# The finishing stage of an RWKV-7 time mixing, with its variances kept as rows of heads

## Chip, cores and metric

The kernel runs on one core of one Trainium2 chip. The metric is the device time of one launch in microseconds (us); lower is better.

## What is computed

The program is one inference step of a two-layer decoder: 512 prompt tokens and 8 sample tokens, so T = 520 columns, with 1024 features. Layer 0 mixes by pooling and sparse attention, layer 1 by RWKV-7 time mixing; each is followed by an output projection, an MLP and a gated embedding. The change lies in the end of the time mixing, behind the scan over the tokens. There are 16 heads of 64 features:

```
o, s_fin = wkv7_scan(s_init, hs(r), hs(decay), hs(k), hs(v), kk, hs(a))
mean = jnp.mean(o, axis=-1, keepdims=True)
var = jnp.mean(jnp.square(o - mean), axis=-1, keepdims=True)
o = ((o - mean) * lax.rsqrt(var + LN_X_EPS)).reshape(n, t, d) * ln_w + ln_b
o = o + (jnp.sum(hs(r) * hs(k) * r_k, axis=-1, keepdims=True) * hs(v)).reshape(n, t, d)
y = (o * g) @ wo
```

Here g is sigmoid(xg @ g1) @ g2. All of it is float32.

## The kernel before

Activations lie with features on the partitions: a tensor of 1024 features is 8 chunks (KC = 8, index m) of 128 partitions by 520 columns, and each chunk holds two heads. The program is a list of blocks; a block names an instruction list for each engine, the engines meet at its end, and inside it they are ordered by semaphores that are written out by hand. Layer 1 runs mix_and_project, rates, chunks (the scan over 8 chunks of 64 tokens), sample_state, and then `output`, the stage that is changed. Behind it stands tail(1): the output projection (it multiplies what `output` leaves in R by the weights), MLP and embedding, in split float32 products on TensorE (line 249).

In what follows a **product** is one call of the helper `product` (line 2404): the same 128-row matrix times both halves of 260 columns of a chunk, in two banks of PSUM. It stands in the trace as four MATMUL and four LDWEIGHTS records of line 2407.

The stage `output` works chunk by chunk:

- GpSimd (POOL): R*K (line 2399), then times the column r_k (line 2400), into one of three buffers rkv; from the fourth chunk on it waits for `gated` of three chunks before.
- TensorE (PE): for each chunk four products: the sum over the heads for the mean, with a matrix headones of two 64x64 blocks of ones; the same matrix for the bonus sum r*k*r_k; the same for the sum of squares; and the gate, g2 times tg. All sums come out spread over the 64 partitions of their head. It begins when g2 has come by DMA.
- ScalarE (ACT): the squares of the centred chunk (line 2444) and the square root (line 2450).
- VectorE (DVE): centre (line 2463), bonus times V (line 2466), then for each chunk variance plus epsilon (line 2474), reciprocal (line 2477), centre and bonus of chunk m + 2, scale by ln_w and by the root (line 2484), add ln_b and the bonus (line 2486), times the gate (line 2489, read from PSUM), which counts `gated`.

On TensorE and VectorE the order is that of the program text: a wait holds up all that is behind it. The mean uses banks 0 and 1, the bonus 2 and 3, the squares 4 and 5, the gate 6 and 7, each with a single buffer.

Two older stages already have rows of heads, and are of use for reading prices. project_in of layer 0 sums squares with to_rows (128 rows by 20 columns, line 713), adds an epsilon (line 755) and takes a reciprocal (line 757) and a root (line 747) on 20 partitions, and spreads the result with from_rows (20 rows by 128 columns, line 724); VectorE reads it at line 761. The stage rates does the same for keys (lines 1820, 1862, 1880, 1843), VectorE multiplies at line 1883 and GpSimd at line 1812. sample_state, just before `output`, has products of 512 columns (line 2317).

Of the kernel before, what the change touches and what calls it, by code (L numbers as in the profile page):

```python
# [17 lines left out]
ALU = mybir.AluOpType  # L18
# [117 lines left out]
def build(nc, a, o):  # L136

    with ExitStack() as top:
        sb = lambda ctx, name, shape, dt=F32: ctx.enter_context(nc.sbuf_tensor(name, shape, dt))
        sem = lambda name: top.enter_context(nc.semaphore(name))  # L140
# [1507 lines left out]
        def layer1():  # L1648
            with ExitStack() as c0:
                R = full  # L1650
                with ExitStack() as c1:
# [11 lines left out]
                    output(R, K, V, L, A, tg)  # L1663
# [701 lines left out]
        def output(R, K, V, O, B, tg):  # L2365

            with ExitStack() as ctx:
                g2 = sb(ctx, "g2", [128, D])
                csq = sb(ctx, "csq", [128, 3, T])
                rkv = sb(ctx, "rkv", [128, 3, T])  # L2370
                rs = sb(ctx, "rs", [128, 2, T])
                rk_step = sem("rk_step")
                rk_ready = sem("rk_ready")
                mean_done = sem("mean_done")
                bonus_done = sem("bonus_done")
                var_done = sem("var_done")
                og_done = sem("og_done")
                centred = sem("centred")
                csq_ready = sem("csq_ready")
                bonus_ready = sem("bonus_ready")  # L2380
                var_read = sem("var_read")
                n_var = sem("n_var")
                n_root = sem("n_root")
                gated = sem("gated")
                state["stage"] += 16
                landed = state["stage"]
                with nc.Block(no_gpsimd_drain=True) as block:
                    @block.sync
                    def _(sp):
                        sp.dma_start(g2[:, :], a["rwkv_g2"]).then_inc(stage_in, 16)  # L2390

                    @block.gpsimd
                    def _(pool):
                        step = Chain(pool, rk_step, "rk")
                        for m in range(KC):
                            if m >= 3:
                                pool.wait_ge(gated, m - 2)
                            x = rkv[:, m % 3, :]
                            step(pool.tensor_tensor(x, R[:, m, :], K[:, m, :], ALU.mult))
                            pool.tensor_tensor(x, x, vec[:, V_RK + m:V_RK + m + 1].to_broadcast([128, T]), ALU.mult)\  # L2400
                                .then_inc(rk_ready, 1)

                    @block.tensor
                    def _(pe):
                        def product(bank, w, x, done):
                            for hf in range(2):
                                mm = pe.matmul(P[:, bank + hf, 0:HT], w, x[:, hf * HT:(hf + 1) * HT],
                                               start=True, stop=True)
                            mm.then_inc(done, 1)

                        def mean(m):
                            if m:
                                pe.wait_ge(centred, m)
                            product(0, headones[:, :], O[:, m, :], mean_done)

                        def bonus(m):
# [3 lines left out]
                            product(2, headones[:, :], rkv[:, m % 3, :], bonus_done)  # L2420

                        pe.wait_ge(stage_in, landed)
                        for m in range(2):
                            mean(m)
                            bonus(m)
                        for m in range(KC):
                            pe.wait_ge(csq_ready, m + 1)
                            if m:
                                pe.wait_ge(var_read, m)
                            product(4, headones[:, :], csq[:, m % 3, :], var_done)  # L2430
                            if m + 2 < KC:
                                mean(m + 2)
                                bonus(m + 2)
                            if m:
                                pe.wait_ge(gated, m)
                            product(6, g2[:, m * 128:(m + 1) * 128], tg[:, :], og_done)

                    @block.scalar
                    def _(act):
                        def square(m):  # L2440
                            act.wait_ge(centred, m + 1)
                            if m >= 3:
                                act.wait_ge(var_done, m - 2)
                            act.activation(csq[:, m % 3, :], O[:, m, :], ACT.Square).then_inc(csq_ready, 1)

                        square(0)
                        square(1)
                        for m in range(KC):
                            act.wait_ge(n_var, m + 1)
                            act.activation(rs[:, m % 2, :], rs[:, m % 2, :], ACT.Sqrt).then_inc(n_root, 1)  # L2450
                            if m + 2 < KC:
                                square(m + 2)

                    @block.vector
                    def _(dve):
# [4 lines left out]
                        def centre(m):  # L2460
                            x = O[:, m, :]
                            dve.wait_ge(mean_done, m + 1)
                            dve.scalar_tensor_tensor(out=halves(x), in0=sums(0), scalar=-1.0 / HD, in1=halves(x),
                                                     op0=ALU.mult, op1=ALU.add).then_inc(centred, 1)
                            dve.wait_ge(bonus_done, m + 1)
                            dve.tensor_tensor(halves(rkv[:, m % 3, :]), halves(V[:, m, :]), sums(2), ALU.mult)\
# [155 lines left out]
```

## Time and profile before

| | us |
|---|---|
| three runs: median (lowest to highest) | 2191.14 (2186.61 to 2192.37) |
| the profiled execution, own time | 2192.04 |
| its span, first to last instruction | 2190.2 |
| busy in the span: TensorE, VectorE, ScalarE, GpSimd | 1953.3, 865.6, 644.8, 708.6 |
| mean granted TensorE clock, as a share of 2.4 GHz | 0.918 |

The stage `output` takes the stretch from 1625.2 to 1697 us of the span. In the views of the trace a line of the timeline has the start, the duration and the engine, then line, operation, and written tile <- read tiles, and in brackets the idle time before it and what ended that. Times are us, means of groups ns. A granted clock of 1.00 is 2.4 GHz, 0.50 is 1.2 GHz; a figure between is a stretch with both. Ends of matmuls are modelled, and a busy TensorE may be one that streams little.

### The profile page before, as it was taken

The numbers are of one execution on the slowest core, as the hardware profiler recorded it, in microseconds if no ns is written. First come the engines' busy times: TensorE is split into PE (matmuls) and PEld (weight loads), VectorE is DVE, ScalarE is ACT, GpSimd is POOL, SyncE is SP. The second block draws the span as 40 slices with busy tenths as digits, with TensorE's granted clock in tenths as the row PEclk, the third lists the DMA queues.
The fourth block names the chain that finished last, engine by engine and source line by source line (L and its number), as shares of the span: only waits on it lengthen the run. The fifth ranks groups of instructions, "written<-read, shape, count | busy, mean of one in ns | idle before, by whom it ended". The sixth has DMA issues, their size and how long they took to land. (4 is left out here: it accounts for less than half of the span.)

```text
span 2190.2 us, 50130 instructions
## 1 busy us (share of the span) xinstructions
PE 1953.3 (89%) x22715; PEld 1783.5 (81%) x22715; DVE 865.6 (40%) x1193; ACT 644.8 (29%) x1019; POOL 708.6 (32%) x320
## 2 busy tenths in 40 slices
PE   6997796999999999996888869999655999999998
PEld 5995574669999999993887649999323999999998
DVE  2004347755420242427122145654589542024242
ACT  3221344664331332231222212222001433133221
POOL 2410003553344344321222123333532344434432
PEclk9996897999999999997888659999877999999999
DMA  7203961242442222221110000000210232222210
GB/s 214 69 1 112 334 212 59 89 165 97 154 183 98 96 97 95 79 78 38 58 59 20 14 11 4 4 4 4 102 48 0 97 106 88 87 97 96 88 69 40
DMA packets 51870, 184.37 MB, mean 84 GB/s; under 512 B 15238, under 2 KB 25378, under 8 KB 37450
## 3 DMA queue, kind: packets, MB, share of 16 engines
q1 hardware_dynamic: 51658, 181.16, 24.2%
q8 instruction: 179, 2.93, 0.5%
q14 instruction: 33, 0.27, 0.0%
HBM read 173.28 MB, written 16.25 MB: 87 GB/s over the span
## 5 line engine op out<-in xcount | busy, mean ns | idle before, releaser
L293 POOL TENSOR_TENSOR ws_t<-ring,ws_t 128x2048 fp32r<-128x2048 f32 x80 | 368.3, 4603 | 597.0 <-ACT ws_t L266 597.0
L249 PE MATMUL P<-hidh,ws_t 128*128 128x260 f32 x2688 | 436.0, 284 | 10.3 <-DVE hidl L306 10.3
L249 PE MATMUL P<-uh,ws_t 128*128 128x260 f32 x2560 | 417.4, 284 | 6.2 <-DVE ul L362 6.2
L249 PEld LDWEIGHTS P<-hidh,ws_t 128*128 128x128 f32 x2688 | 371.8, 190 | 11.1 <-issue 11.1
L249 PEld LDWEIGHTS P<-uh,ws_t 128*128 128x128 f32 x2560 | 354.7, 190 | 7.3 <-DVE ul L362 6.8
L249 PE MATMUL P<-hidl,ws_t 128*128 128x260 f32 x1344 | 271.7, 284 | 0.0
L249 PE MATMUL P<-ul,ws_t 128*128 128x260 f32 x1280 | 258.5, 284 | 0.0
L266 ACT ACTIVATE ws_t<-ring 128x2048 fp32r<-128x2048 f32 x80 | 152.8, 1910 | 286.4 <-PE P L249 286.4
L249 PEld LDWEIGHTS P<-hidl,ws_t 128*128 128x128 f32 x1344 | 208.0, 189 | 0.0
L249 PEld LDWEIGHTS P<-ul,ws_t 128*128 128x128 f32 x1280 | 197.7, 189 | 0.0
L249 PE MATMUL P<-xmh,ws_mix 128*128 128x260 f32 x768 | 144.1, 308 | 26.5 <-DVE xml L306 26.5
L521 DVE TENSOR_TENSOR h<-h,P 128x520 f32<-128x520 f32 x48 | 33.4, 697 | 337.4 <-PE P L249 337.4
L249 PEld LDWEIGHTS P<-xmh,ws_mix 128*128 128x128 f32 x768 | 119.3, 209 | 33.4 <-issue 18.2
L1528 POOL TENSOR_SCALAR S_<-S_,st_ 128x512 f32<-128x512 f32 (+3 forms) x72 | 81.3, 1146 | 189.6 <-DVE st_ L1573 189.6
L544 DVE SCALAR_TENSOR_TENSOR act<-P,rstd 128x520 f32<-128x520 f32 x64 | 44.8, 700 | 213.5 <-PE P L249 212.1
L293 POOL TENSOR_TENSOR ws_mix<-ring,ws_mix 128x2048 fp32r<-128x2048 f32 x12 | 54.7, 4562 | 188.7 <-ACT ws_mix L266 188.7
L2160 POOL TENSOR_TENSOR ring<-G,level 128x512 f32<-128x512 f32 x48 | 69.6, 1450 | 142.1 <-DVE ring L2240 90.5
L249 PE MATMUL P<-xh_in,ws_in 128*128 128x260 f32 x640 | 105.2, 286 | 8.0 <-DVE xl_in L306 8.0
L493 ACT ACTIVATE sqr<-act 128x520 f32<-128x520 f32 x64 | 40.8, 638 | 217.8 <-DVE act L544 217.8
L306 DVE TENSOR_TENSOR hidl<-sqr,hidh 128x520 fp32r<-128x520 f32 x64 | 101.3, 1583 | 4.1 <-ACT hidh L302 4.1
L249 PEld LDWEIGHTS P<-xh_in,ws_in 128*128 128x128 f32 x640 | 89.5, 192 | 8.7 <-issue 8.1
L249 PE MATMUL P<-xml,ws_mix 128*128 128x260 f32 x384 | 83.9, 303 | 0.0
(347 smaller groups left out, 2999.5 us busy)
## 6 DMA issues: line engine op xcount, KB each, us to landing
ring<-in_weights SPq DMA_DIRECT2D x104, 1024.0 KB, 4.9
ring<-in_rows SPq DMA_DIRECT2D x32, 384.0 KB, 4.5
raw<-in_rows SPq DMA_DIRECT2D x32, 384.0 KB, 4.8
ring<-in_cv_slc SPq DMA_DIRECT2D x64, 128.0 KB, 2.2
full<-in_win_k SPq DMA_DIRECT2D x8, 512.0 KB, 4.0
ring<-in_win_v SPq DMA_DIRECT2D x8, 512.0 KB, 4.2
out_win_k<-in_win_k SPq DMA_DIRECT2D x8, 512.0 KB, 5.9
out_win_v<-in_win_v SPq DMA_DIRECT2D x8, 512.0 KB, 6.6
```

The source lines that it names most:

```text
L249: mm = pe.matmul(P[:, n // 2 % 2 * 4 + 2 * m + hf, 0:HT], w, xs[:, i * nk + k, hf * HT:(hf + 1) * HT], start=first_k and w is wh and xs is xh,
L266: act.activation(ws[:, u % 2, 0, :], ring[:, u % RING, :], ACT.Copy).then_inc(whead_ready, 1)
L293: pool.tensor_tensor(ws[:, u % 2, 1, :], ring[:, u % RING, :], ws[:, u % 2, 0, :].bitcast(F32), ALU.subtract).then_inc(wsplit_ready, 1)
L306: dve.tensor_tensor(dst, src, xh.bitcast(F32), ALU.subtract).then_inc(xsplit_ready, 1)
L493: act.activation(sqr[:, m % 2, :], act_[:, m % 2, :], ACT.Square).then_inc(hid_squared, 1)
L521: dve.tensor_tensor(hv, hv, tile(t + m), ALU.add).then_inc(tile_free, 1)
L544: dve.scalar_tensor_tensor(out=halves(act_[:, m % 2, :]), in0=tile(t + m), scalar=0.0, in1=halves(rstd[:, :]), op0=ALU.max, op1=ALU.mult)\
L1528: mm = pool.tensor_scalar(x, x, st[:, w % SB, 4 + j:5 + j], None, ALU.mult)
L2160: pool.tensor_tensor(XL[:, e % 2, :, :], G[:, c % 2, 0, :, 0, :], level[:, lv, :].unsqueeze(1).to_broadcast([128, KC, CH]), ALU.mult).then ...
```

## The change

Semaphores of layer 0 are allocated apart and are cleared and freed by GpSimd ahead of tail(0). In `output`, the product r_k goes into the matrix: ScalarE makes eight matrices rkones, headones times r_k. The squares of each centred chunk, scaled by 1/64, are summed into 20 rows of heads (16 of them used) with to_rows, all eight chunks into one pair of banks; one add of the epsilon, one reciprocal and one root on these rows follow. from_rows spreads them back (`factor`). VectorE scales out of PSUM, GpSimd adds the bonus, and VectorE adds ln_b and multiplies by the gate in one instruction. Means and factors have two pairs of banks in turn, and so have the gates, of which one is the bonus's. R*K and the squares have eight chunks of their own (N_ and A are free by then). The buffers and semaphores are declared ahead of the block; three DMAs, each with a semaphore of its own, bring to_rows, from_rows and g2.

```diff
@@ -137,7 +137,16 @@
 
     with ExitStack() as top:
         sb = lambda ctx, name, shape, dt=F32: ctx.enter_context(nc.sbuf_tensor(name, shape, dt))
-        sem = lambda name: top.enter_context(nc.semaphore(name))
+        layer0_sems = []
+        in_layer0 = []
+
+        def sem(name):
+
+            if not in_layer0:
+                return top.enter_context(nc.semaphore(name))
+            layer0_sems.append(nc.alloc_semaphore(name=name))
+            return layer0_sems[-1]
+
...
-                    output(R, K, V, L, A, tg)
+                    output(R, K, V, L, A, N_, tg)
...
                 with nc.Block(no_gpsimd_drain=True) as block:
                     @block.sync
                     def _(sp):
-                        sp.dma_start(g2[:, :], a["rwkv_g2"]).then_inc(stage_in, 16)
+                        for i, (dst, src) in enumerate(((to_rows[:, :, :], "to_rows"), (from_rows[:, :, :], "from_rows"),
+                                                        (g2[:, :], "rwkv_g2"))):
+                            sp.dma_start(dst, a[src]).then_inc(const_in[i], 16)
 
                     @block.gpsimd
                     def _(pool):
-                        step = Chain(pool, rk_step, "rk")
                         for m in range(KC):
-                            if m >= 3:
-                                pool.wait_ge(gated, m - 2)
-                            x = rkv[:, m % 3, :]
-                            step(pool.tensor_tensor(x, R[:, m, :], K[:, m, :], ALU.mult))
-                            pool.tensor_tensor(x, x, vec[:, V_RK + m:V_RK + m + 1].to_broadcast([128, T]), ALU.mult)\
-                                .then_inc(rk_ready, 1)
+                            pool.tensor_tensor(KV[:, m, :], R[:, m, :], K[:, m, :], ALU.mult).then_inc(rk_ready, 1)
+                        for m in range(KC):
+                            pool.wait_ge(scaled, m + 1)
+                            pool.wait_ge(bonus_ready, m + 1)
+                            pool.tensor_tensor(O[:, m, :], O[:, m, :], KV[:, m, :], ALU.add).then_inc(added, 1)
 
                     @block.tensor
                     def _(pe):
-                        def product(bank, w, x, done):
+                        def product(bank, w, x, start=True, stop=True, rows=128):
                             for hf in range(2):
-                                mm = pe.matmul(P[:, bank + hf, 0:HT], w, x[:, hf * HT:(hf + 1) * HT],
-                                               start=True, stop=True)
-                            mm.then_inc(done, 1)
+                                mm = pe.matmul(P[0:rows, bank + hf, 0:HT], w, x[:, hf * HT:(hf + 1) * HT],
+                                               start=start, stop=stop)
+                            return mm
 
                         def mean(m):
-                            if m:
-                                pe.wait_ge(centred, m)
-                            product(0, headones[:, :], O[:, m, :], mean_done)
+                            if m >= 2:
+                                pe.wait_ge(centred, m - 1)
+                            product((0, 2)[m % 2], headones[:, :], O[:, m, :]).then_inc(mean_done, 1)
 
                         def bonus(m):
                             pe.wait_ge(rk_ready, m + 1)
                             if m:
                                 pe.wait_ge(bonus_ready, m)
-                            product(2, headones[:, :], rkv[:, m % 3, :], bonus_done)
-
-                        pe.wait_ge(stage_in, landed)
-                        for m in range(2):
-                            mean(m)
-                            bonus(m)
+                            product(6, rkones[:, m, :], KV[:, m, :]).then_inc(bonus_done, 1)
+
+                        def row_sums(m):
+                            pe.wait_ge(csq_ready, m + 1)
+                            mm = product(4, to_rows[:, m, :], SQ[:, m, :], m == 0, m == KC - 1, HROWS)
+                            if m == KC - 1:
+                                mm.then_inc(rows_done, 1)
+
+                        def factor(m):
+                            if m >= 2:
+                                pe.wait_ge(scaled, m - 1)
+                            product((0, 2)[m % 2], from_rows[:, m, :], rows[:, :]).then_inc(factor_done, 1)
+
+                        def gate(m):
+                            if m >= 2:
+                                pe.wait_ge(gated, m - 1)
+                            product((4, 6)[m % 2], g2[:, m * 128:(m + 1) * 128], tg[:, :]).then_inc(og_done, 1)
+
+                        mean(0)
+                        mean(1)
+                        pe.wait_ge(const_in[0], 16)
+                        pe.wait_ge(rkones_ready, KC)
                         for m in range(KC):
-                            pe.wait_ge(csq_ready, m + 1)
-                            if m:
-                                pe.wait_ge(var_read, m)
-                            product(4, headones[:, :], csq[:, m % 3, :], var_done)
                             if m + 2 < KC:
                                 mean(m + 2)
-                                bonus(m + 2)
-                            if m:
-                                pe.wait_ge(gated, m)
-                            product(6, g2[:, m * 128:(m + 1) * 128], tg[:, :], og_done)
+                            if m == 0:
+                                bonus(0)
+                            row_sums(m)
+                        for m in range(1, KC):
+                            bonus(m)
+                        pe.wait_ge(const_in[1], 16)
+                        pe.wait_ge(const_in[2], 16)
+                        pe.wait_ge(rows_read, 1)
+                        gate(0)
+                        pe.wait_ge(centred, KC)
+                        pe.wait_ge(rows_root, 1)
+                        factor(0)
+                        factor(1)
+                        pe.wait_ge(bonus_ready, KC)
+                        gate(1)
+                        for m in range(2, KC):
+                            factor(m)
+                            gate(m)
 
                     @block.scalar
                     def _(act):
-                        def square(m):
+                        for m in range(KC):
+                            act.activation(rkones[:, m, :], headones[:, :], ACT.Copy, scale=vec[:, V_RK + m:V_RK + m + 1])\
+                               .then_inc(rkones_ready, 1)
+                        for m in range(KC):
                             act.wait_ge(centred, m + 1)
-                            if m >= 3:
-                                act.wait_ge(var_done, m - 2)
-                            act.activation(csq[:, m % 3, :], O[:, m, :], ACT.Square).then_inc(csq_ready, 1)
-
-                        square(0)
-                        square(1)
-                        for m in range(KC):
-                            act.wait_ge(n_var, m + 1)
-                            act.activation(rs[:, m % 2, :], rs[:, m % 2, :], ACT.Sqrt).then_inc(n_root, 1)
-                            if m + 2 < KC:
-                                square(m + 2)
+                            act.activation(SQ[:, m, :], O[:, m, :], ACT.Square, scale=HD ** -0.5).then_inc(csq_ready, 1)
+                        act.wait_ge(rows_inv, 1)
+                        act.activation(rows[:, :], rows[:, :], ACT.Sqrt).then_inc(rows_root, 1)
 
                     @block.vector
...
                         def centre(m):
-                            x = O[:, m, :]
                             dve.wait_ge(mean_done, m + 1)
-                            dve.scalar_tensor_tensor(out=halves(x), in0=sums(0), scalar=-1.0 / HD, in1=halves(x),
+                            x = halves(O[:, m, :])
+                            dve.scalar_tensor_tensor(out=x, in0=sums((0, 2)[m % 2]), scalar=-1.0 / HD, in1=x,
                                                      op0=ALU.mult, op1=ALU.add).then_inc(centred, 1)
+
+                        def bonus(m):
                             dve.wait_ge(bonus_done, m + 1)
-                            dve.tensor_tensor(halves(rkv[:, m % 3, :]), halves(V[:, m, :]), sums(2), ALU.mult)\
+                            dve.tensor_tensor(halves(KV[:, m, :]), halves(V[:, m, :]), sums(6), ALU.mult)\
                                .then_inc(bonus_ready, 1)
 
-                        centre(0)
-                        centre(1)
+                        def scale(m):
+                            dve.wait_ge(factor_done, m + 1)
+                            x = halves(O[:, m, :])
+                            dve.scalar_tensor_tensor(out=x, in0=x, scalar=col(V_LNW, m), in1=sums((0, 2)[m % 2]),
+                                                     op0=ALU.mult, op1=ALU.mult).then_inc(scaled, 1)
+
+                        def gate(m):
+                            dve.wait_ge(added, m + 1)
+                            dve.wait_ge(og_done, m + 1)
+                            dve.scalar_tensor_tensor(out=halves(R[:, m, :]), in0=halves(O[:, m, :]), scalar=col(V_LNB, m),
+                                                     in1=sums((4, 6)[m % 2]), op0=ALU.add, op1=ALU.mult)\
+                               .then_inc(gated, 1)
+
                         for m in range(KC):
-                            r = rs[:, m % 2, :]
-                            dve.wait_ge(var_done, m + 1)
-                            dve.tensor_scalar(halves(r), sums(4), 1.0 / HD, 64e-5, ALU.mult, ALU.add)\
-                               .then_inc(var_read, 1)
-                            dve.wait_ge(var_read, m + 1)
-                            dve.reciprocal(r, r).then_inc(n_var, 1)
+                            centre(m)
+                        bonus(0)
+                        bonus(1)
+                        dve.wait_ge(centred, KC)
+                        dve.wait_ge(rows_done, 1)
+                        dve.tensor_scalar(halves(rows[:, :]), P[0:HROWS, 4:6, 0:HT], 64e-5, None, ALU.add)\
+                           .then_inc(rows_read, 1)
+                        dve.wait_ge(rows_read, 1)
+                        dve.reciprocal(rows[:, :], rows[:, :]).then_inc(rows_inv, 1)
+                        for m in range(2, KC):
+                            bonus(m)
+                        scale(0)
+                        scale(1)
+                        for m in range(KC):
                             if m + 2 < KC:
-                                centre(m + 2)
-                            x = O[:, m, :]
-                            dve.wait_ge(n_root, m + 1)
-                            dve.wait_ge(centred, m + 1)
-                            dve.wait_ge(bonus_ready, m + 1)
-                            step(dve.scalar_tensor_tensor(out=x, in0=x, scalar=col(V_LNW, m), in1=r,
-                                                          op0=ALU.mult, op1=ALU.mult))
-                            step(dve.scalar_tensor_tensor(out=x, in0=x, scalar=col(V_LNB, m), in1=rkv[:, m % 3, :],
-                                                          op0=ALU.add, op1=ALU.add))
-                            dve.wait_ge(og_done, m + 1)
-                            dve.tensor_tensor(halves(R[:, m, :]), halves(x), sums(6), ALU.mult).then_inc(gated, 1)
+                                scale(m + 2)
+                            gate(m)

...
+        in_layer0.append(True)
         layer0()
+        in_layer0.clear()
+        nc.clear_and_free_semaphores(layer0_sems)
         tail(0, U_OUT)
```

## Rows read from the trace of the kernel before

**Rows 1.** The page, busy time of the engines over the whole span

```profile
PE 1953.3 (89%) x22715; PEld 1783.5 (81%) x22715; DVE 865.6 (40%) x1193; ACT 644.8 (29%) x1019; POOL 708.6 (32%) x320
```

**Rows 2.** Timeline of the stage: start, duration, engine, line, tiles

```profile
1625.27 1.28 POOL L2399 TENSOR_TENSOR rkv<-full,K 128x520 f32<-128x520 f32 x1 [20.30 <-POOLq L2299]
...
1628.84 2.10 PE L2407 MATMUL P<-L,headones 128*128 128x260 f32 x4 [14.82 <-DMA g<-in_rwkv_g]
...
1636.94 0.85 PEld L2407 LDWEIGHTS P<-rkv,headones 128*128 128x128 f32 x4
...
1637.82 0.85 PEld L2407 LDWEIGHTS P<-tg,g 128*128 128x128 f32 x4
...
1646.51 2.10 PE L2407 MATMUL P<-rkv,headones 128*128 128x260 f32 x4 [4.14 <-POOL rkv L2400]
...
1654.09 1.14 PE L2407 MATMUL P<-rkv,headones 128*128 128x260 f32 x4 [1.14 <-POOL rkv L2400]
...
1696.17 0.69 DVE L2489 TENSOR_TENSOR full<-L,P 128x520 f32<-128x520 f32 x1
1697.24 0.63 ACT L277 ACTIVATE ws_t<-ring 128x512 fp32r<-128x512 f32 x1 [2.69 <-PEq L2387]
```

**Rows 3.** Groups of the stage by line and shape: busy us, mean ns, idle before

```profile
L2477 DVE RECIPROCAL rs<-rs 128x520 f32<-128x520 f32 x8 | 27.2, 3403 | 0.3
...
L2486 DVE SCALAR_TENSOR_TENSOR L<-L,vec,rkv 128x520 f32<-128x520 f32 x8 | 6.1, 760 | 0.3
...
L2474 DVE TENSOR_SCALAR rs<-P 128x520 f32<-128x520 f32 x8 | 5.5, 694 | 1.3 <-PE P L2407 1.3
L2466 DVE TENSOR_TENSOR rkv<-V,P 128x520 f32<-128x520 f32 x8 | 5.5, 691 | 1.8 <-PE P L2407 1.5
L2463 DVE SCALAR_TENSOR_TENSOR L<-P,L 128x520 f32<-128x520 f32 x8 | 5.2, 652 | 7.3 <-PE P L2407 7.3
```

**Rows 4.** Stretches of the stage: busy PE, PEld, DVE, ACT, POOL; granted clock; DMA

```profile
1634.00:1636.00 2.00, 2.00 (x8) 1.65 (x8) 1.09 (x2) 0.81 (x2) 0.00 (x0) 0.78 0.00 0
...
1646.50:1651.90 5.40, 5.39 (x13) 4.23 (x14) 4.89 (x6) 1.19 (x2) 0.28 (x1) 0.50 0.00 0
...
1674.00:1676.00 2.00, 0.00 (x0) 0.00 (x0) 1.97 (x3) 0.00 (x0) 1.28 (x1) 0.96 0.00 0
1676.00:1678.00 2.00, 0.89 (x2) 0.80 (x3) 2.00 (x1) 0.00 (x0) 1.05 (x1) 0.50 0.00 0
```

**Rows 5.** Timeline of project_in of layer 0: reciprocal of the rows, then two reads

```profile
171.82 3.39 DVE L757 RECIPROCAL ring<-ring 20x520 f32<-20x520 f32 x1
...
178.07 0.76 DVE L761 SCALAR_TENSOR_TENSOR Z<-Z,qg,P 128x520 f32<-128x520 f32 x1 [2.85 <-PE P L724]
179.81 0.76 DVE L761 SCALAR_TENSOR_TENSOR Z<-Z,qg,P 128x520 f32<-128x520 f32 x1 [0.98 <-PE P L724]
```

**Rows 6.** Stretches: to_rows products (164), from_rows products (176), dense with gaps (1036), sample_state (1595)

```profile
164.00:170.00 6.00, 6.00 (x29) 2.13 (x27) 0.00 (x0) 4.45 (x8) 0.00 (x0) 1.00 0.00 0
176.00:193.60 17.60, 17.60 (x40) 13.05 (x40) 6.80 (x9) 0.00 (x0) 0.00 (x0) 0.50 0.00 0
...
1036.00:1048.00 12.00, 9.57 (x36) 7.79 (x35) 8.16 (x12) 3.18 (x5) 0.00 (x0) 0.50 0.01 1
1595.00:1613.00 18.00, 13.51 (x26) 3.68 (x26) 17.03 (x26) 0.00 (x0) 9.97 (x7) 1.00 0.00 1
```

**Rows 7.** Groups from 1275 to 1291.6 us, GpSimd beside VectorE

```profile
L1812 POOL TENSOR_TENSOR A<-A,N_ 128x520 f32<-128x520 f32 x8 | 10.2, 1278 | 51.8 <-DVE N_ L1883 51.8
L1883 DVE TENSOR_TENSOR N_<-N_,P 128x520 f32<-128x520 f32 x8 | 5.6, 695 | 9.5 <-PE P L1843 9.5
```

**Rows 8.** Groups of the page: VectorE with two operands in SBUF beside GpSimd's line 293

```profile
L306 DVE TENSOR_TENSOR hidl<-sqr,hidh 128x520 fp32r<-128x520 f32 x64 | 101.3, 1583 | 4.1 <-ACT hidh L302 4.1
```

**Rows 9.** Covers of small edits: a ScalarE copy (group), GpSimd's start in tail(0) (timeline)

```profile
L2119 ACT ACTIVATE Y<-P 128x128 f32<-128x128 f32 x50 | 14.0, 280 | 74.7 <-PE P L1988 74.1
...
500.15 4.61 POOL L293 TENSOR_TENSOR ws_t<-ring,ws_t 128x2048 fp32r<-128x2048 f32 x1 [15.42 <-ACT ws_t L266]
```

More of the change, by code:

```diff
@@ L2363, in _, with output @@
                         step(dve.tensor_copy(L[:, :, SEQ:T].rearrange("p n s -> p s n"), sa[:, :, :]))
-        def output(R, K, V, O, B, tg):
+        def output(R, K, V, O, SQ, KV, tg):
             with ExitStack() as ctx:
                 g2 = sb(ctx, "g2", [128, D])
[L2369 to L2372, printed above, removed]
+                rkones = sb(ctx, "rkones", [128, KC, 128])
+                to_rows = sb(ctx, "to_rows3", [128, 10, HROWS])
+                from_rows = sb(ctx, "from_rows3", [HROWS, 10, 128])
+                rows = sb(ctx, "rows3", [HROWS, T])
+                const_in = [sem(f"o_const_in{i}") for i in range(3)]
                 rk_ready = sem("rk_ready")
+                rkones_ready = sem("rkones_ready")
                 mean_done = sem("mean_done")
-                bonus_done = sem("bonus_done")
-                var_done = sem("var_done")
-                og_done = sem("og_done")
                 centred = sem("centred")
                 csq_ready = sem("csq_ready")
+                rows_done = sem("o_rows_done")
+                rows_read = sem("o_rows_read")
+                rows_inv = sem("o_rows_inv")
+                rows_root = sem("o_rows_root")
+                bonus_done = sem("bonus_done")
                 bonus_ready = sem("bonus_ready")
-                var_read = sem("var_read")
-                n_var = sem("n_var")
-                n_root = sem("n_root")
+                factor_done = sem("factor_done")
+                scaled = sem("o_scaled")
+                added = sem("o_added")
+                og_done = sem("og_done")
                 gated = sem("gated")
-                state["stage"] += 16
-                landed = state["stage"]
                 with nc.Block(no_gpsimd_drain=True) as block:
```

## The prediction, made before the changed kernel was run

> **What bounds the kernel now.** I read the page first: over the whole span TensorE is busy 89% and VectorE 40% [rows 1], so most of the kernel is a matmul problem. That average says nothing of this stage, so the timeline comes next. Stage `output` begins at 1625.25 us with GpSimd's first product and ends with the last gate product on VectorE at 1696.86; ScalarE opens tail(1) 0.4 us later [rows 2]. tail(1) can't begin before, so the stage's 71.6 us lie wholly in the time, and a microsecond saved in it is one saved in the whole. The groups by line show what fills it: VectorE. Eight reciprocals of 128x520 are 27.2 us, and every VectorE group but the centring (7.3 us, most of it at the start) has been idle under 2 us [rows 3]. A reader should see here a stage bound by VectorE with TensorE running in bursts: its granted clock lies at 0.50 while products of 1646.5 to 1651.9 run, reaches 1.00 only after a long stretch of them, and is back at 0.50 by 1676 after an idle stretch [rows 4]. That has cost nothing so far, because VectorE was the later one.
>
> **What the change takes from VectorE.** Seven of eight reciprocals (7 x 3.40), seven of eight variance reads (7 x 0.69), and the adds of line 2486 (8 x 0.76): 23.8 + 4.9 + 6.1 = 34.8 us [rows 3]. If VectorE stayed the bound, the stage would take about 37 us. It doesn't: the new order makes VectorE and TensorE wait for each other, and TensorE has 40 products instead of 32. So I follow the path through both.
>
> **Prices of a product.** At the high clock products that follow each other start 0.88 us apart (1636.94 to 1637.82); one that starts after a wait takes 1.14 [rows 2]. At the low clock one after a wait takes 2.10 [rows 2], and the from_rows products of layer 0, back to back, feed VectorE every 1.73 to 1.74 us (178.07 to 179.81) [rows 5]. A hand-over costs about 0.05. VectorE: centre 0.65, bonus 0.69 [rows 3], reciprocal on 20 partitions 3.39 and a scale that reads PSUM 0.76 [rows 5]; the add on the rows I take at 0.69, the price of the 128-partition one [rows 3]. Gate and scale are both taken at 0.76.
>
> **The path, in stretches.** First the start. Means no longer wait for g2; TensorE can begin at 1625.25 and not at 1628.84 [rows 2].
> - A, to the end of bonus(1)'s product: 18 products on TensorE (8 means, 8 row sums, 2 bonuses), none of which waits long, as two others lie between each centred chunk and its row sum. The first 3 run cold, since the clock was 0.50 for some 6 us after products began at 1628.84 (0.78 in the slice from 1634) [rows 2, 4]. 3 x 1.73 + 15 x 0.88 + 0.3 for the end of the last = 18.7.
> - B: bonus(1) 0.69, add 0.69, reciprocal 3.39, bonus(2) 0.69 = 5.4 on VectorE. Sum 24.1. TensorE has only bonus(2)'s product to do and is then idle 3.6 us.
> - C: bonuses 3 to 7 share one pair of banks. TensorE's bonus(m) waits for VectorE to have read bonus(m-1), so each turn is a product after a wait plus a multiply: 2.10 + 0.69 + 0.09 = 2.88 cold, 1.92 warm; times five 14.4, or 9.6.
> - D: gate(0), factor(0), factor(1), gate(1), factor(2) behind bonus(7)'s product, then scale(2) and gate(0) on VectorE: 5 x 1.73 - 0.7 + 1.5 = 9.5 cold, 5.2 warm.
> - E: a ring. TensorE's gate(m+2) waits until VectorE has done gate(m), factor(m+3) stands behind it, VectorE's scale(m+3) needs that, and gate(m+1) stands behind scale(m+3). Five turns of 2.10 + 1.73 + 1.52 + 0.08 = 5.43 cold, 1.14 + 0.88 + 1.60 = 3.62 warm: 27.2 or 18.1.
> - F: the last gate product and multiply, 2.9 or 2.0.
>
> All warm behind A: 18.7 + 5.4 + 9.6 + 5.2 + 18.1 + 2.0 = 59.0, a gain of 12.6. All cold behind A: 18.7 + 5.4 + 14.4 + 9.5 + 27.2 + 2.9 = 78.1, a loss of 6.5. So the clock decides the sign.
>
> **Which clock.** Four rows bear on it [rows 6]. Products with to_rows (128 rows of the array, 20 columns) ran at 1.00: stretch A can warm up. Products with from_rows (20 rows) ran without a gap for 17.6 us, TensorE 100% busy, and stayed at 0.50. Dense full products with gaps, busy 9.57 of 12 us, stayed at 0.50 too. But a TensorE already warm kept 1.00 with gaps, busy 13.51 of 18 us, and all of that with 128 rows. Stretch B's idle 3.6 us should bring the clock down, as one did before 1676 [rows 4]. C, busy 2.1 of 2.9, should stay down like the stretch from 1036. In D six products run back to back, three of them of 128 rows, and there the clock may rise. In E half of the work is from_rows, and the other half has gaps: I take it that a raised clock is lost after the first turn or two. The forecast is therefore cold in C and E with one warm stretch: D at 6.4 and one turn of E at 3.6, which gives 78.1 - 3.1 - 1.8 = 73.2, or 1.6 more than before.
>
> The Trainium skill, "TensorE: Matmul & The Clock Gate", Part 1, says that the clock follows how busy TensorE has been, and its advice is only to leave no long idle gaps; it does not tell narrow products from full ones. By that rule the row with from_rows would have stood at 1.00; it stood at 0.50 for 17.6 us [rows 6].
>
> **What I cost at nothing.** The rkones matrices are eight copies of 128x128 on ScalarE, 0.28 each by the nearest row [rows 9]: 2.2 us, under the first two means (3.5 us). If they were twice as long, mean(2) would wait 1 us. The to_rows DMA is the first of three; g2 took 3.6 us from the stage's start to the first product [rows 2], and the two cold means cover 3.5, so between 0 and 1 us. from_rows and g2, queued behind it on SP, are needed over 20 us later. R*K on GpSimd, eight of 1.28, is done in 10.3 us, long before bonus(1). ScalarE's squares (0.64) run beside A; its table load for the root falls into the reciprocal. GpSimd's adds take 1.28 and were not slowed beside a VectorE that reads PSUM [rows 7]; scale(m+1) is done a whole turn before add(m+1) is needed, so 1.28 of 3.6 or 5.4 is covered. The clearing of layer 0's semaphores stands on GpSimd ahead of tail(0), where it waited 15.4 us for its first split [rows 9]: nothing, and if uncovered a few instructions.
>
> **Rivals.**
> 1. TensorE stays at 1.2 GHz from the reciprocal to the end: 78.1, 2198.5 us. This is the slower one. Place: stretch D. It decides if the six products there do not raise the clock. For: half of them are from_rows, and before them C runs with gaps. Against: in this stage 5 to 6 us of products did raise it. Chance 0.2.
> 2. The clock, once raised in D, holds through E: 18.7 + 5.4 + 14.4 + 6.4 + 18.1 + 2.0 = 65.0, 2185.4 us. For: sample_state held 1.00 with gaps. Against: it had no narrow products. Chance 0.13.
> 3. TensorE counts as busy whatever the rows, and the idle 3.6 us is too short to drop the clock: 59.0, 2179.4 us. For: only the idle stretch of rows 4 tells of a drop. Against: rows 6. Chance 0.13. [...]
> 4. GpSimd's adds and VectorE hinder each other. Beside GpSimd's line 293 a VectorE subtraction with both operands in SBUF took 1.58 [rows 8], against 0.69 to 0.76 otherwise. With 16 scale and gate instructions 0.8 longer the stage is 13 longer, 2206. Against: these read PSUM, like line 1883, which took 0.695 [rows 7]. Chance 0.04.
>
> **How the numbers follow.** The sum is made against the profiled execution: 2192.04 + 1.6 = 2193.6 us. That execution lies 0.9 above the median of the three runs, 2191.14, whose spread is 5.8. The forecast has a chance of 0.5, with a range of its own of 2190 to 2196. To hold 8 in 10 the range has to take in rival 1 with a microsecond for the DMA and the copies (2199.5) and rival 2 (2185.4) with part of the way to rival 3: 2181 to 2199.5. A measurement of this kernel tells 0.3%, 6.6 us, from no change. Slower by more: half of rival 1, which lies on that edge, and rival 4, 0.14. Faster: rival 3 and half of rival 2, 0.2. The rest is the same, 0.66.
>
> **What would show it right or wrong.** In the profile of the changed kernel: VectorE's busy time down by some 35 us while the stage shrinks by far less. VectorE idle in front of the bonus multiplies waiting for TensorE (right if 2.1 us each, wrong if 1.1), and in the ring in front of each scale, with turns of 5.4 us cold or 3.6 warm. TensorE waiting for VectorE's gate in front of each gate product. The granted clock: 1.00 in most of A, 0.50 in C, one raised stretch in D, 0.50 in E. A clock of 1.00 through E makes the forecast wrong on the fast side; a GpSimd add much above 1.3 us or a stage longer than 80 us on the slow side.

## The result, and the profile after

The changed kernel takes 2202.14 us (median of 5 runs, 2200.61 to 2205.61), the kernel before 2191.14 in the same rounds (2186.61 to 2195.8). The ratio is 1.0052, interval 1.0033 to 1.0070: slower by 11.0 us. The profiled execution took 2200.61 us, with a span of 2198.8.

The busy line of the page, to be held against [rows 1]:

```profile
PE 1974.5 (90%) x22747; PEld 1787.5 (81%) x22747; DVE 834.8 (38%) x1171; ACT 643.1 (29%) x1020; POOL 709.4 (32%) x320
```

VectorE has lost 31 us of work, TensorE has gained 21. The groups of the stage (busy, mean ns, idle before and what ended it) answer to [rows 3]; the lines are those of the changed kernel: 2507 scale, 2513 gate, 2501 bonus, 2496 centre:

```profile
L2507 DVE SCALAR_TENSOR_TENSOR L<-L,vec,P 128x520 f32<-128x520 f32 x8 | 6.0, 755 | 28.5 <-PE P L2419 28.5
L2513 DVE SCALAR_TENSOR_TENSOR full<-L,vec,P 128x520 f32<-128x520 f32 x8 | 5.9, 751 | 1.6 <-PE P L2419 1.6
L2496 DVE SCALAR_TENSOR_TENSOR L<-P,L 128x520 f32<-128x520 f32 x8 | 5.6, 700 | 12.3 <-PE P L2419 12.3
L2501 DVE TENSOR_TENSOR N_<-V,P 128x520 f32<-128x520 f32 x8 | 5.5, 686 | 13.8 <-PE P L2419 13.8
...
L2526 DVE RECIPROCAL rows<-rows 20x520 f32<-20x520 f32 x1 | 3.4, 3392 | 0.0
```

The reciprocals are gone, 27.2 us to 3.4, and in their place VectorE is idle for 28.5 + 13.8 + 12.3 us in front of scales, bonuses and centres, every time waiting for TensorE. The timeline shows the stage's ends, a turn of stretch A, the reciprocal, one bonus turn and one turn of the ring:

```profile
1623.32 0.33 SPq L2404 DMA_DIRECT2D to_rows<-in_to_rows  x1
...
1633.78 0.70 DVE L2496 SCALAR_TENSOR_TENSOR L<-P,L 128x520 f32<-128x520 f32 x1 [1.36 <-PE P L2419]
...
1635.84 0.70 DVE L2496 SCALAR_TENSOR_TENSOR L<-P,L 128x520 f32<-128x520 f32 x1 [1.36 <-PE P L2419]
...
1645.09 3.39 DVE L2526 RECIPROCAL rows<-rows 20x520 f32<-20x520 f32 x1
...
1649.18 2.07 PE L2419 MATMUL P<-N_,rkones 128*128 128x260 f32 x4 [3.46 <-DVE N_ L2501]
1651.30 0.70 DVE L2501 TENSOR_TENSOR N_<-V,P 128x520 f32<-128x520 f32 x1 [2.26 <-PE P L2419]
1652.14 2.07 PE L2419 MATMUL P<-N_,rkones 128*128 128x260 f32 x4 [0.88 <-DVE N_ L2501]
...
1678.31 0.76 DVE L2507 SCALAR_TENSOR_TENSOR L<-L,vec,P 128x520 f32<-128x520 f32 x1 [4.22 <-PE P L2419]
1678.98 0.75 DVE L2513 SCALAR_TENSOR_TENSOR full<-L,vec,P 128x520 f32<-128x520 f32 x1
1679.78 2.10 PE L2419 MATMUL P<-tg,g 128*128 128x260 f32 x4 [1.52 <-DVE full L2513]
1681.81 2.10 PE L2419 MATMUL P<-rows,from_rows 20*128 20x260 f32 x4
1683.95 0.76 DVE L2507 SCALAR_TENSOR_TENSOR L<-L,vec,P 128x520 f32<-128x520 f32 x1 [4.22 <-PE P L2419]
...
1704.57 0.76 DVE L2513 SCALAR_TENSOR_TENSOR full<-L,vec,P 128x520 f32<-128x520 f32 x1 [1.60 <-PE P L2419]
1705.70 0.63 ACT L286 ACTIVATE ws_t<-ring 128x512 fp32r<-128x512 f32 x1 [56.55 <-PEq L2399]
```

From 1623.3 to the end of the last gate at 1705.33 are 82.0 us, against 71.6 before: 10.4 us. Behind it both kernels take the same (493.5 and 493.3 us to the end of the span), ahead of it this execution was 1.9 shorter. A turn of the ring is 5.64 us (1678.31 to 1683.95), a bonus turn 2.96, a turn of mean and row sum in A 2.06 (1633.78 to 1635.84). The granted clock, by stretches of the path as the prediction cut them (columns as in [rows 4]):

```profile
1629.00:1644.00 15.00, 14.73 (x59) 6.96 (x57) 4.82 (x8) 5.10 (x7) 4.34 (x4) 1.00 0.00 1
1644.00:1649.20 5.20, 1.13 (x5) 0.72 (x5) 5.00 (x4) 0.64 (x1) 0.00 (x0) 0.98 0.00 0
1649.20:1663.00 13.80, 10.28 (x21) 6.30 (x22) 2.79 (x4) 0.00 (x0) 0.00 (x0) 0.50 0.00 1
1663.00:1674.00 11.00, 9.62 (x21) 5.70 (x19) 3.54 (x5) 0.00 (x0) 3.06 (x3) 0.50 0.00 0
1674.00:1705.40 31.40, 22.75 (x44) 12.85 (x44) 8.62 (x13) 0.00 (x0) 7.19 (x6) 0.50 0.00 0
```

1.00 in stretch A; then, from the end of the reciprocal until the stage ends, 0.50 without a break. The six products of D, from bonus(7) to factor(2), have no pause between them, and the clock does not move:

```profile
1661.00:1672.60 11.60, 11.60 (x24) 7.32 (x24) 2.20 (x3) 0.00 (x0) 2.56 (x2) 0.50 0.01 1
```

### The profile page after: what moved, and what is told of

Same layout as the page of the kernel before. It is cut to its first block and busy times, and to the rows that moved or that the text cites. A ratio compares the mean times of both kernels' runs of the same rounds, so it can differ in the third digit from the quotient of the medians.

```text
span 2198.8 us, 50169 instructions
## 1 busy us (share of the span) xinstructions
PE 1974.5 (90%) x22747; PEld 1787.5 (81%) x22747; DVE 834.8 (38%) x1171; ACT 643.1 (29%) x1020; POOL 709.4 (32%) x320
```

## The experiments

Below, the stage is the time from the first DMA issue to the end of the last gate in each profile: 71.6 us before, 82.0 after. Ratios are against the kernel before, timed in the same rounds.

**1. The changed kernel again**, no edit.

> The changed kernel once more, beside the others. If the low clock from the reciprocal to the end belongs to the order of its work and not to one execution, the profile shows 0.50 in C, D and E again, ring turns of 5.64 us and a stage of 81 to 84 us. If the clock can rise in D by chance, a stage of 72 to 78.

2203.08 us, ratio 1.0052 (1.0035 to 1.0069), stage 81.8; the clock was 0.50 in every slice of 2 us from 1654 to the end at 1710. The low clock belongs to the kernel and not to one execution of it.

**2. Fillers in the bonus turns.**

```diff
+                        def fill(n):
+                            for i in range(n):
+                                pe.matmul(P[:, 0, 0:252], headones[:, :], K[:, i % KC, 0:252], start=True, stop=True)
                         def bonus(m):
                             pe.wait_ge(rk_ready, m + 1)
+                            if m >= 3:
+                                if m == 3:
+                                    pe.wait_ge(centred, KC)
+                                fill(7 if m == 3 else 1)
                             if m:
```

> Filler matmuls (7 of 252 columns before bonus 3, 1 before each of bonus 4 to 7, result thrown away) keep TensorE occupied where it waits for VectorE. Theory 1 (the idle stretch under the reciprocal drops the clock, and narrow from_rows products with waits can't hold it): clock 1.00 up to stretch D, bonus turns of about 2.0 us instead of 2.95, and 0.50 again after one to three turns of the ring; stage 70 to 75 us instead of 82.0. Theory 2 (narrow products count like full ones, only the idle stretch matters): clock 1.00 to the end, ring turns of 3.8 us, stage about 62. Theory 3 (the clock is not what costs): fillers only add work, stage 82 or more.

2189.93 us, ratio 0.9999 (0.9986 to 1.0012), stage 72.5. The windows, and VectorE's turns in C:

```profile
1644.00:1656.00 12.00, 10.27 (x41) 7.16 (x41) 4.46 (x7) 0.34 (x1) 0.02 (x1) 1.00 0.01 1
1660.00:1690.00 30.00, 22.24 (x44) 12.85 (x44) 7.91 (x12) 0.00 (x0) 7.24 (x6) 0.50 0.00 0
```

```profile
1645.46 0.70 DVE L2509 TENSOR_TENSOR N_<-V,P 128x520 f32<-128x520 f32 x1 [1.24 <-PE P L2419]
1647.39 0.70 DVE L2509 TENSOR_TENSOR N_<-V,P 128x520 f32<-128x520 f32 x1 [1.24 <-PE P L2419]
```

With more work on TensorE the stage is 9.5 us shorter. A bonus turn is 1.93 us at 1.00, and most of stretch D is fast too. But the clock was lost inside D, sooner than I had expected, before the ring began with its first gate product at 1660.18. TensorE had no pause before it fell; it was running factors and gates in turn (the first factor at 1653.96):

```profile
1652.00:1657.40 5.40, 5.39 (x22) 3.90 (x23) 2.21 (x3) 0.00 (x0) 1.42 (x2) 1.00 0.00 0
1657.40:1658.60 1.20, 1.20 (x4) 0.43 (x2) 0.00 (x0) 0.00 (x0) 1.10 (x1) 0.52 0.00 0
```

The ring's turns are 5.64 again. The idle reciprocal is one cause of the low clock, and it is not the only one.

**3. Factors on all 128 rows.** from_rows and the rows are padded with zeros.

```diff
-                from_rows = sb(ctx, "from_rows3", [HROWS, 10, 128])
-                rows = sb(ctx, "rows3", [HROWS, T])
+                from_rows = sb(ctx, "from_rows3", [128, 10, 128])
+                wide = sb(ctx, "rows3", [128, T])
+                rows = wide[0:HROWS, :]
...
-                            product((0, 2)[m % 2], from_rows[:, m, :], rows[:, :]).then_inc(factor_done, 1)
+                            product((0, 2)[m % 2], from_rows[:, m, :], wide[:, :]).then_inc(factor_done, 1)
...
+                        dve.memset(wide[:, :], 0.0).then_inc(rows_zero, 1)
```

> from_rows and the rows are padded with zeros to 128 partitions, so that a factor product uses all 128 rows of the array; the same count of products, the same order. Theory 1 (narrow products keep the clock down in D): bonus turns stay at 2.95 us and 0.50, the clock rises inside D or in the first turns of the ring; factors follow gates 1.73 us apart instead of 2.03 while cold; stage 66 to 70 us if the clock then holds, 75 if it falls again in the ring. Theory 2 (the waits in the ring keep the clock down, width has no part): 0.50 to the end, ring turns 5.3 instead of 5.64, stage about 80.

2184.52 us, ratio 0.9977 (0.9962 to 0.9992), stage 67.2, that is 14.8 less than the changed kernel. TensorE's timeline through D, then two windows:

```profile
1659.87 2.07 PE L2423 MATMUL P<-N_,rkones 128*128 128x260 f32 x4 [0.88 <-DVE N_ L2505]
1661.73 1.94 PE L2423 MATMUL P<-tg,g 128*128 128x260 f32 x4
1663.47 2.76 PE L2423 MATMUL P<-rows,from_rows 128*128 128x260 f32 x8
1666.07 1.04 PE L2423 MATMUL P<-tg,g 128*128 128x260 f32 x4
1666.94 1.04 PE L2423 MATMUL P<-rows,from_rows 128*128 128x260 f32 x4
1669.50 1.14 PE L2423 MATMUL P<-tg,g 128*128 128x260 f32 x4 [1.52 <-DVE full L2517]
```

```profile
1650.00:1662.00 12.00, 8.48 (x18) 5.31 (x18) 2.81 (x5) 0.00 (x0) 0.00 (x0) 0.50 0.01 1
1666.00:1688.00 22.00, 12.90 (x54) 9.23 (x52) 10.10 (x15) 0.00 (x0) 10.24 (x8) 1.00 0.00 0
```

The same order, the same waits, the same number of products; only rows of zeros are multiplied in addition. C is cold as before, the clock rises inside D (products of 1.04 from 1666), and the ring then holds 1.00 with turns of 3.54 us, although TensorE is busy only 12.90 of 22 us in it. In the changed kernel it was busy 22.75 of 31.4 us and stayed at 0.50. So neither the waits nor the share of busy time explains the difference; what the edit changes on TensorE is the rows of the array that the factors use. It also takes away the change of shape between gate and factor, and that is not what held the clock: factors alone, with no other product between them, stood at 0.50 [rows 6], and full products in turn with row sums of 20 columns run at 1.00 in stretch A.

**4. Both**, fillers and wide factors; the edits of 2 and 3.

> The fillers of e1_fill_bonus and the padded factors of e2_wide_factor together: no wait is taken away, only the clock is held. Theory 1: clock 1.00 from A to the end, bonus turns 2.0 us, ring turns 3.54 as in e2_wide_factor; stage 59 to 61 us, the 59.0 of the all-warm sum. If the stage stays above 64, something besides clock, waits and widths is missing from the sum.

2179.2 us, ratio 0.9940 (0.9924 to 0.9957), stage 60.6:

```profile
1635.60:1689.50 53.90, 41.21 (x166) 26.57 (x165) 24.28 (x31) 5.37 (x8) 13.51 (x11) 1.00 0.00 0
```

TensorE came into stretch D at 1.00 as in experiment 2, and with wide factors the clock did not fall. Not one wait was taken away, and the stage is 21.4 us shorter than the changed kernel's, 11.0 shorter than before. With the clock held (and no change of width at the factors) the change would have been a gain.

**5. The order in the ring.**

```diff
-                        for m in range(2, KC):
-                            factor(m)
-                            gate(m)
+                        factor(2)
+                        for m in range(2, KC):
+                            if m + 1 < KC:
+                                factor(m + 1)
+                            gate(m)
```

> On TensorE factor(m+1) is issued ahead of gate(m), nothing else. Theory 1 (the ring gate(m), gate(m+2), factor(m+3), scale(m+3), gate(m+1) makes TensorE and VectorE take turns): VectorE's wait before each scale goes, a turn is two products only, 4.1 us cold or 2.1 warm instead of 5.64; stage 66 to 72 us. Theory 2 (the clock alone decides, the ring is covered): TensorE is the bound either way and the stage stays within 2 us of 82.0.

2192.86 us, ratio 1.0015 (1.0003 to 1.0027), stage 71.6:

```profile
1682.20 0.76 DVE L2509 SCALAR_TENSOR_TENSOR L<-L,vec,P 128x520 f32<-128x520 f32 x1 [2.64 <-PE P L2419]
1682.88 0.75 DVE L2515 SCALAR_TENSOR_TENSOR full<-L,vec,P 128x520 f32<-128x520 f32 x1
1686.26 0.75 DVE L2509 SCALAR_TENSOR_TENSOR L<-L,vec,P 128x520 f32<-128x520 f32 x1 [2.64 <-PE P L2419]
```

A turn is 4.06 us: two cold products back to back and nothing else. Swapping two instructions brings the stage back to the 71.6 us of before (the whole kernel is still 0.15% above it), and TensorE stays the bound, cold. Theory 2 of the expectation falls.

**6. Three pairs of banks for the bonuses.** TensorE's bonus(m) waits for bonus_ready of m - 3 and not of m - 1:

```diff
                             if m:
-                                pe.wait_ge(bonus_ready, m)
-                            product(6, rkones[:, m, :], KV[:, m, :]).then_inc(bonus_done, 1)
+                            if m == 1:
+                                pe.wait_ge(centred, KC)
+                            if m >= 3:
+                                pe.wait_ge(bonus_ready, m - 2)
+                            product((6, 0, 2)[m % 3], rkones[:, m, :], KV[:, m, :]).then_inc(bonus_done, 1)
```

VectorE reads the same banks, and factor(0) waits for the last bonus.

> The bonuses use three pairs of banks in turn (6, 0, 2) instead of one. TensorE then runs ahead into the reciprocal's 3.4 us with two more products and needs no wait for VectorE in most bonus turns. Theory 1: stretch C goes from 14.7 us to 4 to 9 us, and where TensorE keeps busy under the reciprocal the clock may hold into D; stage 62 to 71 us. Theory 2 (bonus turns are bound by something else than the single bank pair): C stays at about 14 us and the stage at about 81.

2182.89 us, ratio 0.9971 (0.9953 to 0.9989), stage 67.7. The last bonus is read 5.8 us after the end of the reciprocal (1648.40 to 1654.20) and not 15.3; the clock fell behind the idle stretch under the reciprocal all the same (0.50 in the slice from 1650), but rose again while the products of the bonuses ran without long waits (0.97 in the slice from 1652, 1.00 in those from 1654 and 1656). It was lost once more behind the factors of D, before the ring's first gate product at 1659.94 (0.74 in the slice from 1658, 0.50 from 1660, turns of 5.64).

**7. 5 and 6 together.**

> Three pairs of banks for the bonuses and factor(m+1) ahead of gate(m), together; factors still narrow. Theory 1: both gains add, 82.0 - 14.3 (bank pairs alone) - 10.4 (order alone) = 57 us if the clock falls in the ring as it did in each of them, down to 49 if TensorE, busier now, holds it. Rival (one gain hides the other, since either alone leaves TensorE bound at 1.2 GHz): 65 or more.

2174.53 us, ratio 0.9935 (0.9911 to 0.9958), stage 58.4. The gains add: 82.0 - 10.4 - 14.3 = 57.3. And one window settles what waits have to do with it:

```profile
1664.00:1684.00 20.00, 19.75 (x40) 11.81 (x40) 7.97 (x12) 0.00 (x0) 7.30 (x6) 0.50 0.00 0
```

TensorE is busy 19.75 of 20 us, gates and narrow factors in turn, and stands at 0.50.

**8. 7 with wide factors.**

> e10_rings_wide_both without the padded to_rows: banks in turn, order, 128-row factors. Theory 1: the row sums at 20 columns cost the turns of A 2.06 us instead of 1.75, seven times 0.3, so the stage is 1.5 to 2.5 us longer than the 44.1 of e10_rings_wide_both unless the clock rises earlier; 45 to 47 us. Rival (the switch costs nothing on the path): 44.

2168.68 us, ratio 0.9886 (0.9860 to 0.9911), stage 47.8, 0.8 above the range. The widths are in it as expected; what I had left out is that the clock fell once more behind the reciprocal, to rise again 3.4 us later. The pause before it was not longer than that of experiment 11, where the clock stayed at 1.00. Here the twelve records of bonus products behind the pause, first in this run, then in experiment 11:

```profile
1651.75 4.55 PE L2423 MATMUL P<-N_,rkones 128*128 128x260 f32 x12 [2.83 <-DVE N_ L2508]
```

```profile
1648.50 2.87 PE L2425 MATMUL P<-N_,rkones 128*128 128x260 f32 x12 [2.83 <-DVE N_ L2510]
```

With one profile of each, why the same pause cost the clock in one and not in the other stays open.

**9. to_rows padded to 128 columns**, alone in the changed kernel.

```diff
-                to_rows = sb(ctx, "to_rows3", [128, 10, HROWS])
+                to_rows = sb(ctx, "to_rows3", [128, 10, 128])
...
-                            mm = product(4, to_rows[:, m, :], SQ[:, m, :], m == 0, m == KC - 1, HROWS)
+                            mm = product(4, to_rows[:, m, :], SQ[:, m, :], m == 0, m == KC - 1, 128)
```

> Only to_rows is padded with zeros to 128 columns, so that the row sums write 128 partitions. Theory 1 (products of two widths after each other cost TensorE some 0.15 us a switch at the high clock): the turns of stretch A fall from 2.06 to 1.76 us, the reciprocal starts 1.7 to 1.9 us earlier after the stage's start, C, D and E unchanged, stage 80. Rival (the 2.06 come from VectorE's or ScalarE's hand-overs): turns stay at 2.06 us, stage 82.

2203.39 us, ratio 1.0070 (1.0047 to 1.0094), stage 83.0 where I had expected 80. The turns of A did fall from 2.06 to 1.75 us:

```profile
1639.59 0.70 DVE L2498 SCALAR_TENSOR_TENSOR L<-P,L 128x520 f32<-128x520 f32 x1 [1.05 <-PE P L2421]
1641.34 0.70 DVE L2498 SCALAR_TENSOR_TENSOR L<-P,L 128x520 f32<-128x520 f32 x1 [1.05 <-PE P L2421]
```

but the padded matrix is a DMA of 640 KB that takes 4.8 us to land, and TensorE stood still for it:

```profile
1630.06 2.10 PE L2421 MATMUL P<-L,headones 128*128 128x260 f32 x4 [1.01 <-DMA to_rows<-in_to_rows]
```

The clock rose only at about 1634.6, nine us into the stage (0.61 in the slice from 1633), against five us in the changed kernel; that the pause delayed it is likely and not shown. So the price of a switch of width is shown by the turns; the edit alone gained nothing.

**10. The adds on VectorE.** GpSimd's second loop goes, and in front of each gate stands

```diff
+                            dve.wait_ge(scaled, m + 1)
+                            dve.wait_ge(bonus_ready, m + 1)
+                            dve.tensor_tensor(O[:, m, :], O[:, m, :], KV[:, m, :], ALU.add).then_inc(added, 1)
```

> The bonus is added by VectorE in front of each gate instead of by GpSimd. Theory 1 (GpSimd's adds are off the path, VectorE's own are on the ring): each ring turn grows by 0.7 to 0.8 us to 6.4, stage 86 to 87. Rival (GpSimd's 1.28 us adds hold up the ring): turns fall below 5.64, stage under 82.

2209.45 us, ratio 1.0093 (1.0069 to 1.0118), stage 86.7; turns of 6.38 us (1685.68 to 1692.06):

```profile
1685.68 0.76 DVE L2503 SCALAR_TENSOR_TENSOR L<-L,vec,P 128x520 f32<-128x520 f32 x1 [4.22 <-PE P L2415]
...
1692.06 0.76 DVE L2503 SCALAR_TENSOR_TENSOR L<-L,vec,P 128x520 f32<-128x520 f32 x1 [4.22 <-PE P L2415]
```

GpSimd's part of the change is sound: it takes 0.74 us a turn off the ring.

**11. Everything**: 7 with both matrices padded.

> Everything together: three pairs of banks for the bonuses, factor(m+1) ahead of gate(m), from_rows and to_rows padded to 128. Theory 1: clock 1.00 from A to the end with at most a short fall, no switches of width, stage 43 to 48 us, 24 to 28 us faster than before. Rival (a new bound appears, VectorE's 26 us or the start-up of the chain): stage above 50.

2162.38 us, ratio 0.9885 (0.9855 to 0.9916), stage 44.1, at 1.00 from six us after its start:

```profile
1630.00:1668.00 38.00, 33.34 (x148) 27.05 (x146) 24.37 (x32) 5.74 (x8) 14.41 (x12) 1.00 0.01 3
```

Here the DMA of to_rows was waited for too, but for less (0.7 us in the weight loads' group). This version and number 8 are 23 to 25 us faster than the kernel before and 33 or more than the changed one; their ratios don't tell the two apart.

## Why the prediction was wrong

The frame held and its main choice did not. Stretch by stretch, forecast against the profile after:

| stretch | forecast | all cold, as summed | measured |
|---|---|---|---|
| A, start to bonus(1)'s product | 18.7 | 18.7 | 20.4 |
| B, reciprocal | 5.4 | 5.4 | 5.3 |
| C, bonus turns | 14.4 | 14.4 | 14.8 |
| D, to gate(0) | 6.4 | 9.5 | 10.3 |
| E, ring | 25.4 | 27.2 | 28.2 |
| F, end | 2.9 | 2.9 | 3.0 |
| sum | 73.2 | 78.1 | 82.0 |

- **What was right.** That the 34.8 us taken from VectorE would mostly not be seen, because the new order makes the engines wait for each other; both waits and their places; C and E cold (though I had forecast one raised turn for E, and it had none); the adds, copies, DMAs and the clearing of semaphores at nothing (GpSimd again waited 15.4 us in tail(0); ScalarE's table load came at 1641.34, ahead of the reciprocal and not in it, at no cost either); the all-warm sum, 59.0, which experiment 4 measured at 60.6.
- **The step that failed: "in D six products run back to back, three of them of 128 rows, and there the clock may rise".** It did not, in either profile: 11.6 us of products without a pause at 0.50. That was worth 3.1 us in D and 1.8 in E. The row that said so was [rows 6], 17.6 us of factors at 0.50: I had read it for factors alone, and for a mixture I had gone by "5 to 6 us of products did raise it", which was seen with full products only. Experiment 3 makes the factors full, and the clock rises in D; experiment 2 brings a clock of 1.00 into D, and among the narrow factors it falls; experiment 7 mixes without any pause, and it stays down for 20 us. Rival 1 was the right case, with a chance of 0.2.
- **The term that was missing: a change of width.** Cold, factor starts 2.03 us after gate (1679.78 to 1681.81) where I took 1.73; warm, a turn of mean and row sum takes 2.06 and not 1.76. A warm turn has two changes, so one costs 0.15; a cold one costs up to 0.3, for in the cold ring of experiment 5, where the kinds change at every product, a turn of two takes 4.06 and not 3.46. In the sum that is the 1.7 of A, most of the 0.8 of D, and 1.0 of E. Rival 1 without it gave 2198.5, inside the range; the measured median lies 2.6 us above the range. The cold spacing that I used was taken from ten products (40 records) of one shape, the warm one from two full products. The rates stage of the kernel before has kinds in turn and would have shown it: two products of 64 rows and one of 20 columns took 5.61 us there (1235.87 to 1241.48), not 3 x 1.73 = 5.2:

```profile
1235.87 3.83 PE L1831 MATMUL P<-tw,w 64*128 64x260 f32 x8
1239.63 1.92 PE L1820 MATMUL P<-sq,to_rows 128*20 128x260 f32 x4
1241.48 3.83 PE L1831 MATMUL P<-tw,w 64*128 64x260 f32 x8
```

- **Range and chances.** The upper bound was the all-cold sum with one microsecond for DMA and copies. It had nothing for prices of the path itself, though these were read from stretches of one kind of product. "Slower by more" than 0.3% had a chance of 0.14, and it is what came.

The low clock's part is 21.4 us (experiment 4 against the changed kernel, which also removes the switches at the factors), the order of the ring 10.4, the single pair of banks 14.3; they overlap, for all three together gave 34.2 (experiment 8), not 46.1: a product at the low clock also makes each wait for it longer.

The Trainium skill, "TensorE: Matmul & The Clock Gate", Part 1, lets the clock follow how busy TensorE is. The bonus turns of experiment 2 agree with it: with the waits filled they kept 1.00. By it, experiment 7 should have stood at 1.00 in the ring; busy 19.75 of 20 us, it stood at 0.50. The measurement decides.

## What to carry to other kernels

When work is moved from VectorE to TensorE in a stage of small products, price them at the low clock first, and follow every wait in both directions. A buffer that both engines hand over each turn costs the sum of their times (three pairs of banks for one gave 14.3 us here), and so does an instruction that stands behind a wait which it doesn't need (issued one place earlier, it gave 10.4). A matrix of few rows is not a cheap product: it takes as long as a full one, and here it held the clock of the full products around it at half; padding it with zeros was worth 14.8 us. Take prices from stretches in which products alternate as they will in the new code.

## What the runs showed of the hardware that I had not expected

- Products of 20 rows, alternating with full ones without a pause, left TensorE at 1.2 GHz for 20 us (experiment 7), and a TensorE at 2.4 GHz fell to 1.2 among them without a pause before (experiment 2); the same products padded to 128 rows let it rise to 2.4 and stay there with TensorE busy 59% of the time (experiment 3). Products of 20 columns and 128 rows did not hold it down: stretch A of the changed kernel ran at 1.00.
- Two kinds of product in turn, one of them of 20 rows or 20 columns, cost more than two of one kind: a turn of two took 2.06 against 1.75 us at the high clock (row sums, experiment 9), and 4.06 against 2 x 1.73 at the low one (factors, experiment 5).
- A pause of 2.83 us on TensorE was followed by a fall to 1.2 GHz in experiment 8 and by none in experiment 11.
- Work that is thrown away can pay: eleven filler matmuls made the stage 9.5 us shorter (experiment 2).
